# Routing from raw rows, activations beside the down product, and a tail in rows, in a fused decoder step

**Profile.** One profiled execution on the slowest core, in us unless ns is written; L12 is line 12 of the kernel. 1 busy time (PEld: TensorE's weight loads), 2 busy tenths in 40 slices (PEclk: granted clock), 3 DMA queues, 4 the chain that ended last, 5 costly groups with the idle time before them and its releaser, 6 DMA issues.

```text
span 1548.1 us, 21630 instructions
## 1 busy us (share of the span) xinstructions
PE 1448.5 (94%) x6983; PEld 679.9 (44%) x6983; DVE 634.1 (41%) x1394; ACT 294.4 (19%) x746; POOL 89.9 (6%) x74
## 2 busy tenths in 40 slices
PE   8998899999989899999999999999999999999994
PEld 6886686445855333333333333333333333333332
DVE  0497979997223322323323322322332232233225
ACT  1112012445100212121121121112112111211110
POOL 1255420000000000000000000000000000000000
PEclk9899998999998999999999999999999999999997
DMA  9699995992742799999999999999999999999991
GB/s 285 205 356 382 363 305 227 354 393 87 254 182 109 301 373 418 416 419 417 417 418 418 418 415 419 418 417 418 418 418 416 418 419 416 418 418 418 416 416 65
DMA packets 152337, 551.93 MB, mean 357 GB/s; under 512 B 21686, under 2 KB 63199, under 8 KB 117468
## 3 DMA queue, kind: packets, MB, share of 16 engines
q1 hardware_dynamic: 151294, 549.11, 89.9%
q10 hardware_dynamic: 1006, 2.37, 0.4%
HBM read 547.99 MB, written 4.40 MB: 357 GB/s over the span
## 4 chain that ended last, share of the span: by engine, by line
PE 51%; SPq 18%; DMA 16%; DVE 6%; DVEq 4%; issue 3%; ACT 2%; POOL 0%; ACTq 0%; POOLq 0%
PE pb L809 19%; SPq L332 16%; DMA ring<-in_w_gate_up 13%; PE pb L501 8%; PE pb L828 6%; PE pb L761 4%; DVEq L1182 3%; PE pb L792 3%; DMA ring<-in_w_down 1%; PE pb L817 1%; DVEq L1148 1%; DVE proj L1239 1%; PE pb L686 1%; DVE S_smp L1176 1%; PE pb L587 1%
## 5 line engine op out<-in xcount | busy, mean ns | idle before, releaser
L809 PE MATMUL pb<-ring,v_nat 128*64 128x512 f32 x2176 | 517.6, 603 | 16.2 <-DMA ring<-in_w_gate_up 12.6
L828 PE MATMUL pb<-ring,proj 128*64 128x512 f32 x1088 | 252.1, 601 | 16.8 <-DMA ring<-in_w_down 14.7
L809 PEld LDWEIGHTS pb<-ring,v_nat 128*64 128x64 f32 x2176 | 139.5, 137 | 276.0 <-issue 238.0
L501 PE MATMUL pb<-xT,ring 128*128 128x264 f32 x1024 | 236.0, 393 | 12.1 <-DMA ring<-in_w_in 11.3
L501 PEld LDWEIGHTS pb<-xT,ring 128*128 128x128 f32 x1024 | 196.9, 193 | 49.6 <-issue 11.5
L921 ACT COPY v_nat<-pb 128x512 f32<-128x512 f32 (+1 forms) x109 | 63.6, 586 | 695.8 <-PE pb L761 336.6
L1487 DVE TENSOR_TENSOR proj<-pb,asc 128x256 f32<-128x256 f32 x136 | 48.2, 417 | 346.8 <-PE pb L817 346.8
L828 PEld LDWEIGHTS pb<-ring,proj 128*64 128x64 f32 x1088 | 74.4, 138 | 188.8 <-issue 124.3
L1518 DVE TENSOR_TENSOR xT<-xT,pb 128x264 f32<-128x264 f32 x272 | 98.5, 424 | 67.1 <-PE pb L792 66.9
L761 PE MATMUL pb<-proj,v_nat 128*64 128x512 f32 x420 | 98.1, 602 | 0.6 <-DVE v_nat L1420 0.6
L1477 DVE COPY v_nat<-pb 128x512 f32<-128x512 f32 x34 | 23.5, 692 | 176.2 <-PE pb L809 176.2
(11 more groups left out here) (254 smaller groups left out, 959.0 us busy)
## 6 DMA issues: line engine op xcount, KB each, us to landing
ring<-in_w_gate_up SPq DMA_DIRECT2D x272, 1024.0 KB, 20.2
ring<-in_w_down SPq DMA_DIRECT2D x136, 1024.0 KB, 23.9
ring<-in_cache_k SPq DMA_DIRECT2D x64, 512.0 KB, 6.2
ring<-in_cache_v SPq DMA_DIRECT2D x64, 512.0 KB, 7.2
ring<-in_w_in SPq DMA_DIRECT2D x28, 1024.0 KB, 9.1
ring<-q_scratch SPq DMA_DIRECT2D x8, 512.0 KB, 8.5
ring<-in_w_attn_proj SPq DMA_DIRECT2D x4, 1024.0 KB, 11.6
ring<-in_w_conv_proj SPq DMA_DIRECT2D x4, 1024.0 KB, 5.0
```

The lines of the kernel that those rows point to most:

```text
L501: last = mm(pb[m % 2][:, 0:TOK], w[:, k, (m % 2) * P:(m % 2 + 1) * P], src[:, k, :], start=(k == 0), stop=(k == KT - 1))
L809: last = mm(pb[b][half * CAP:(half + 1) * CAP, :], lhs, ring[:, place, c0:c0 + 512], start=c == 0, stop=c == KT - 1)
L828: last = mm(pb[2][half * CAP:(half + 1) * CAP, :], act_buf[:, 2 * k + t, :], ring[:, place + k, c0:c0 + 512], start=k == 0 and t == 0, sto ...
```

**Starting point.**

- median of three runs: 1548.78 us (1546.21 to 1554.55)
- the profiled execution's own time: 1549.82 us
- its span in the profile: 1548.1 us
- TensorE busy: 1448.5 us, 94%
- VectorE busy: 634.1 us, 41%
- ScalarE busy: 294.4 us, 19%
- GpSimd busy: 89.9 us, 6%
- DMA: bytes, mean rate: 551.93 MB, 357 GB/s
- granted TensorE clock, mean: 0.976

**Task.**

```python
def trunk_layer(...):
    # proj = x @ w_in, split into q, k, v, forget logits, conv value, conv gate, two branch gates
    # attention over the prompt; attention of 8 samples over 1024 cached rows each
    # causal depthwise conv (width 31) -> layer_norm -> silu
    ...
    res = alpha * x + (sigmoid(g_attn) * (att @ w_attn_proj)
                       + sigmoid(g_conv) * (conv @ w_conv_proj)) @ w_out
    h = layer_norm(res, ln1_g, ln1_b)
    h = layer_norm(alpha * h + routed_experts(h, ...), ln2_g, ln2_b)

def routed_experts(x, w_router, b_router, w_gate_up, b_gate_up, w_down, b_down):
    logits = x @ w_router + b_router
    top_logits, top_idx = lax.top_k(logits, 4)
    # combine[t, e]: softmax of the four logits, 0 for the other experts
    for e in range(32):
        gu = x @ w_gate_up[e] + b_gate_up[e]
        gate = jnp.minimum(gu[:, :D_FF], 7.0)
        up = jnp.clip(gu[:, D_FF:], -7.0, 7.0)
        act = (up + 1.0) * gate * jax.nn.sigmoid(1.702 * gate)
        out = out + combine[:, e:e + 1] * (act @ w_down[e] + b_down[e])
```

**Patch.**

- Front: the forget logits and the samples' convolution sums are made by fewer and wider products in four partition groups, summed or turned in a second step.
- Loads: w_out goes into places 4 to 7 ahead of the weights of the convolution branch; the first item's chunks go to places 8 to 11 and then 0 to 3; the second item's last four chunks are issued right after the output product.
- Routing: the last tile's raw (not normed) residual is turned and multiplied with the router's weights, half of it between parts of the output product; mean and deviation are applied to the logits.
- Loop: an item's gate-up result is turned after the first chunk of its down product, and its activation is computed during that product, by reordered waits of VectorE and ScalarE (before: after the first gate-up chunk of the next item).
- End: the last two items are scattered as rows into the banks that the turned accumulator is in; the samples' norm is computed in columns; each half of a row tile is stored by itself.

The diff, cut to its core:

```diff
-            for w in (1, 2):
-                for c in range(4):
-                    load_w(proj_w[w][:, :, 256 * c:256 * (c + 1)], SEC + w, c)
-                    place = 4 * w + c
-                    sp.wait_ge(free[place], (K_USES + V_USES if place < 8 else V_USES) + 1)
-                    load_chunk(gate_up(0, 4 * (w - 1) + c), place)
+            for c in range(4):
+                sp.wait_ge(free[4 + c], K_USES + V_USES + 1)
+                sp.dma_start(ring[:, 4 + c, :].rearrange("p (k n) -> p k n", k=KT),
+                             proj_w[2][:, :, 256 * c:256 * (c + 1)]).then_inc(full[4 + c], 16)
+            for c in range(4):
+                load_w(proj_w[1][:, :, 256 * c:256 * (c + 1)], SEC + 1, c)
+                sp.wait_ge(free[8 + c], V_USES + 1)
+                load_chunk(gate_up(0, c), 8 + c)
+            for c in range(4):
+                sp.wait_ge(free[c], SEC + 3)
+                load_chunk(gate_up(0, 4 + c), c)
 
             sp.wait_ge(sem["out_mm"], 5)
-            with sp.Fori(1, E) as e:
+            for c in range(4, 8):
+                load_chunk(gate_up(1, c), c)
+            for k in range(4):
+                sp.wait_ge(sem["weights_used"], 4 + (k + 1))
+                load_chunk(dn_v[0, k, :, :, :], KT + k)
+            for c in range(4):
+                sp.wait_ge(sem["weights_used"], 8 + (c + 1))
+                load_chunk(gate_up(1, c), c)
+            with sp.Fori(2, E) as e:
...
+            pe.wait_ge(sem["forget_loaded"], 32)
+            for k in range(KT):
+                q = 32 * (k % 4)
+                last = mm(pb[6][q:q + 32, 0:TOK], wf[:, k, :], xT[:, k, :], start=k < 4, stop=k >= 4)
+            last.then_inc(sem["small_part"], 1)
+            pe.wait_ge(sem["params_loaded"], 16 * 14)
+            pe.wait_ge(sem["smp_products"], 1)
+            for i in range(2):
+                for half in range(2):
+                    q = 32 * (2 * i + half)
+                    last = mm(pb[7][q:q + 32, :], blk[0:SR, :], state_nat[:, i, 512 * half:512 * (half + 1)],
+                              start=True, stop=True)
+            last.then_inc(sem["small_part"], 1)
             pe.wait_ge(sem["proj_used"], 2 + 8)
...
-            pe.wait_ge(sem["smp_products"], 1)
-            for k in range(KT):
-                for i in range(2):
-                    c0 = k * NS + 4 * i
-                    last = mm(pb[7][:, c0:c0 + 4], state_nat[:, i, k * P:(k + 1) * P], blk[0:SR, :],
-                              start=True, stop=True)
+            pe.wait_ge(sem["small_copied"], 1)
+            for t, (r0, n) in enumerate(TILES):
+                last = mm(pb[6][0:n, t * H:(t + 1) * H], logit_sb[:, r0:r0 + n], head_sum[:, :],
+                          start=True, stop=True)
+            last.then_inc(sem["logit_mm"], 1)
+            pe.wait_ge(sem["small_copied"], 2)
+            for j in range(4):
+                last = tr(bank(7, 4)[:, j, :], conv_part[:, j * P:(j + 1) * P], ident[:, :])
             last.then_inc(sem["smp_conv_mm"], 1)
-
-            pe.wait_ge(sem["forget_loaded"], 32)
-            pe.wait_ge(sem["x_copied"], 2 * NT)
-            for t, (r0, n) in enumerate(TILES):
-                for k in range(KT):
-                    last = mm(pb[6][0:n, t * H:(t + 1) * H], xT[:, k, r0:r0 + n], wf[:, k, :],
-                              start=(k == 0), stop=(k == KT - 1))
-            last.then_inc(sem["logit_mm"], 1)
             with pe.Fori(1, 3) as s:
...
+            def turn_raw(half):
+
+                pe.wait_ge(sem["raw_done"], half + 1)
+                pe.wait_ge(sem["yT_copied"], 4)
+                for k in range(4):
+                    c0 = (4 * half + k) * P
+                    last = tr(bank((0, 7)[half], 4)[:, k, :], h_nat[:, 1, c0:c0 + P], ident[:, :])
+                last.then_inc(sem["y1_turned"], 1)
+
+            def route(t, half=None):
+
+                if half is None:
+                    pe.wait_ge(sem["yT_copied"], 2 * ORDER.index(t) + 2)
+                else:
+                    pe.wait_ge(sem["yT_copied"], 5 + half)
...
+            last_half(range(0, 4))
+            turn_raw(0)
             route(0)
-            for k in range(4, KT):
-                last = mm(pb[6][:, :], mT[:, k, P:2 * P], out_rhs(k, 1), start=False, stop=k == KT - 1)
-            last.then_inc(sem["out_mm"], 1)
+            last_half(range(4, 6))
+            route(1, 0)
+            last_half(range(6, 7))
             ranks(0)
+            last_half(range(7, 8)).then_inc(sem["out_mm"], 1)
 
             def gather_tiles(tiles):
 
                 for t in tiles:
                     for half in range(2):
                         last = mm(pb[3][half * CAP:(half + 1) * CAP, :], sel[:, t, :],
-                                  h_nat[:, t, half * 512:(half + 1) * 512], start=t == 2, stop=t == 1)
+                                  y_rows_1[t][:, half * 512:(half + 1) * 512], start=t == 2, stop=t == 1)
                 return last
 
-            turn_rows(1)
-            route(1)
             pe.wait_ge(sem["sel_ready"], 1)
-            gather_tiles((2, 0))
-            ranks(1)
+            gather_tiles((2,))
+            turn_raw(1)
             pe.wait_ge(sem["sel_ready"], 2)
+            gather_tiles((0,))
+            route(1, 1)
+            ranks(1, own=False)
+            ranks(1, others=False)
+            pe.wait_ge(sem["sel_ready"], 3)
             gather_tiles((1,)).then_inc(sem["gather_mm"], 1)
...
                 gate_up(i, 7, 7)
-                down(i, KT)
+                down(i, KT, range(0, 1))
+                turn_gate_up(i + 1)
+                down(i, KT, range(1, 4))
...
+            with pe.Fori(2, n_items - 1) as i:
                 step(i)
-
-            turn_gate_up(n_items)
+            step(n_items - 1, last=True)
+
+            down(n_items, 0, range(0, 1), 1)
+            turn_sums(1)
             turn_columns(n_items - 2)
-            pe.wait_ge(sem["selT_copied"], n_items - 1)
-            pe.wait_ge(sem["out_copied"], n_items - 1)
-            scatter(n_items - 2, range(4))
-            pe.wait_ge(sem["scatter_added"], n_items * KT + (2 - KT))
-            down(n_items, 0)
+            down(n_items, 0, range(1, 2), 1)
+            scatter_rows(n_items - 2, False)
             turn_columns(n_items - 1)
-            pe.wait_ge(sem["selT_copied"], n_items)
-            pe.wait_ge(sem["out_copied"], n_items)
-            scatter(n_items - 1, range(4))
-
-            for t, (r0, n) in enumerate(TILES):
-                pe.wait_ge(sem["scatter_added"], n_items * KT + 2)
-                for k in range(KT):
-                    last = tr(bank(2 * t + k // 4, 4)[0:n, k % 4, :], accT[:, k, r0:r0 + n], ident[:, :])
-                last.then_inc(sem["y_turned"], 1)
+            down(n_items, 0, range(2, 4), 1)
+            scatter_rows(n_items - 1, True)
+
+            pe.wait_ge(sem["smp8"], 1)
+            mm(pb[7][:, 0:KT * NS], onesm, smp_cols, start=True, stop=True).then_inc(sem["sums8_mm"], 1)
+            pe.wait_ge(sem["smp8"], 2)
+            mm(pb[7][:, KT * NS:2 * KT * NS], onesm, squares8, start=True, stop=True).then_inc(sem["sums8_mm"], 1)
+            pe.wait_ge(sem["smp8"], 3)
+            for k in range(KT):
+                last = tr(bank(k // 4, 4)[0:NS, k % 4, :], smp_cols[:, k, :], ident[:, :])
+            last.then_inc(sem["sums8_mm"], 1)
...
+            place_rows(2).then_inc(sem["sel_ready"], 1)
             choose(0)
-            place_rows(2)
+            place_rows(0).then_inc(sem["sel_ready"], 1)
             residual(1, 1, 5)
-            normalise(1)
-            place_rows(0).then_inc(sem["sel_ready"], 1)
+            spread(P, 2)
+            fence()
+            stt(nmr, mv[:, 0:1], -1.0, rstd, ALU.mult, ALU.mult)
+            fence()
+            stt(shift_1, weight_sum, nmr, br_row, ALU.mult, ALU.add)
+            fence()
             choose(1)
+            ts(y_rows_1[1], h_nat[:, 1, :], mv[:, 0:1], rstd, ALU.subtract, ALU.mult).then_inc(sem["y1_done"], 1)
             place_rows(1).then_inc(sem["sel_ready"], 1)
-            v.tensor_copy(counts, pb[5][:, 3 * E:4 * E])
+            dve.wait_ge(sem["rank_mm"], 4)
...
+            gate_and_up(2, item(1)[0])
+            activations(2)
+            def step(i, last=False):
                 e, c = item(i - 1)
-                gate_and_up(i, e)
                 scatter_columns(i, e, c)
-                activations(i)
                 add_scattered(i - 2, range(4))
-                gather_columns(i + 2)
+                if not last:
+                    gather_columns(i + 2)
+                e, c = item(i)
                 copy_gate_up(i, i * PLACES + KT)
+                gate_and_up(i + 1, e)
+                activations(i + 1)
+
+            with dve.Fori(2, n_items - 1) as i:
+                step(i)
+            step(n_items - 1, True)
...
+            def statistics(t):
+                dve.wait_ge(sem["nat_mm"], 4 + t)
```

(142 more changed lines are left out.)

197 lines of the change are left out of this document (123 added, 74 removed).

**Effect.** Change in run time: -1.5%.

| | before | after |
|---|---|---|
| median time, us (4 runs each) | 1549.84 | 1527.70 (1525.17 to 1528.03) |
| ratio, 95% interval | | 0.9854 [0.9836, 0.9873] |
| span of the profiled execution, us | 1548.1 | 1523.4 |
| TensorE busy, us | 1448.5 | 1437.7 |
| VectorE busy, us | 634.1 | 630.0 |

The change made the kernel about 22 us faster by the medians and 24.7 us by the two profiled executions.

A forecast was written before the change was run, and what follows sets the result against it. The prediction took the weight stream as the bound: its gap-free start, its bytes, and what follows its last byte. Savings of 14 (tail) + 10 (start) + 5 (front) = 29 us took 1549 to 1520 us, range 1509 to 1535.

The forecast's parts named there:

- 14 at the tail: After the last weight byte: early activation saves near 11 us, row scatter and interleaved norm perhaps 3 more.
- 10 at the start of the weight stream: Before the gap-free stream: 5 us of w_out waiting gone, 6 less up to the first item's product; counted as 10.
- 5 in the front: Narrow products of 12.8 us become about 5, forget logits come earlier; 5 of 8 us counted, later stages partly DMA- and VectorE-bound.
- The weight stream sets the loop's pace, so the new order inside it is worth nothing: Item loop: DMA at 418 GB/s, TensorE busy 287.9 of 300 us; reordering activations there is worth nothing in itself.
- The wait for w_out: Before the first item: 5 us of waiting for w_out go away.
- The shorter routing: Output product's end to first item's product: 20 us become 14, with turning and routing half moved ahead, norm on logits.
- the microsecond that the prediction took off for them: Stream's start: item 0 skips waiting for the second item's gather, partly used up by chunk-by-chunk ring freeing; start counted as 10.
- 11 for the early activation: Tail: with the last item's activation ready early, the final down product ends sooner after the last byte, saving near 11 us.
- 3 for row scatter and interleaved norms: Tail: the row scatter and interleaved norm save perhaps 3 us more.
- the final product ends about 2 us after the last byte: Tail: final down product, with activation ready early, ends about 2 us after the last byte, estimated near 1512.6 us before.
- the step that carries a saving on TensorE through a stage that DMA and VectorE pace: Front: 5 of 8 us saved there are counted as reaching the end, though later stages are partly bound by DMA and VectorE.

**Why the prediction held in time, and which of its steps missed.**

The prediction gave 1520 us, within 1509 to 1535, and the changed kernel takes 1527.7: a gain of 22.1 us where 29 were forecast as 14 at the tail, 10 at the start of the weight stream and 5 in the front. The main cause of the gain (24.7 us between the profiled executions) is two shortened stretches at the two ends of the weight stream. The stretch from the end of the convolution branch's projection to the first item's product shrank from 64.5 to 52.3 us, and the one from the last down chunk of the last item but one to the end from 43.5 to 31.9 us. Between them lies the loop, 997.8 us before and 998.6 after, at 418 GB/s in both.

**The weight stream sets the loop's pace, so the new order inside it is worth nothing: right.** With TensorE's old order put back inside the loop the kernel took 1526.5 us and the loop 998.0 us. TensorE has about 4% to spare there, 288.4 of 300 us busy.

**The stream's start, 10 us predicted: 2 us too low, 12.2 us less up to the first item.** The wait for w_out was counted as 5 us. With w_out loaded late again the kernel took 1532.2 us and the stretch grew by 7.6, because the wait costs twice: after 5.7 us without work TensorE was granted 0.50 of its clock, and the samples' product took 6.37 us instead of 3.66. The term that was left out is the clock. The Trainium skill, page "TensorE: Matmul & The Clock Gate", Part 1 on the clock gate, section "What's actually happening", says that the array's clock is 1.2 GHz when it has been idle and 2.4 GHz when it has been busy. The windows around this product agree, with 0.50 behind that wait and 1.00 in the changed kernel. The shorter routing was estimated at 6 us; the way from the end of the output product to the first item shrank from 20.0 to 12.8 us, and with the last tile normed before it is turned the kernel took 1532.2 us and the stretch grew by 5.6. The router product and the gather that stand there alone again ran at 0.50, so part of this too is the clock. Even in the changed kernel TensorE is at 0.50 from 487 to 496 us. Undone one at a time, the two give 13.2 us, 1 more than the whole 12.2; the new places of the first two items' chunks were not undone by themselves, and nothing here shows that they brought anything, or cost the microsecond that the prediction took off for them. Behind these two late starts the loop was 2.0 and 0.7 us shorter, inside the 2.4 us by which it varies anyway, so nothing of the start was shown to be given back.

**The tail, 14 us predicted as 11 for the early activation and 3 for row scatter and interleaved norms: the sum was 2.5 us too high, and the split was wrong.** The step that failed reads that with the activation ready the final product ends about 2 us after the last byte. Before, the last byte landed about 8 us behind the last down chunk of the last item but one (1504.65 to 1512.6). In the changed kernel it lands at about 1499.5, again 8 us behind (an estimate from the transfer rates of the windows there), and the product ends at 1506.35, 6.9 us behind it. Between them TensorE's program has the row scatter of the last item but one (1.92 + 0.79 us) and a turn (0.52 us) between the second and third chunk, and two chunks of 1.8 us each behind them. In the kernel before, the product ended 13.2 us behind the last byte (1525.8 - 1512.6), so both parts together saved 6.3 us up to here, not 11, and another 5.3 us from there to the end (22.35 to 17.05), where 3 were counted. Each part by itself: with the last item's turn late again the kernel took 1532.4 us and the last stretch grew by 6.0; with the column scatter and serial norms back it took 1533.4 us and the stretch grew by 7.6. In the old tail, then, the early activation is worth only 43.5 - 39.6 = 3.9 us, since the final product waits there 6.2 us for the scatter of the last item but one; with the late activation, rows and norms are worth 43.5 - 38.0 = 5.5 us. Each part is worth 2.1 us more beside the other, the early activation never 11 and rows and norms never as little as 3.

Here too the clock is part of it. Windows of the kernel before, over its final down product, and the same product in its loop (start us, us, what):

```profile
1512.00:1516.00 4.00, 2.13 (x8) 1.14 (x8) 3.22 (x9) 0.00 (x0) 0.00 (x0) 0.50 0.21 84
1516.00:1521.00 5.00, 4.79 (x12) 1.52 (x14) 0.07 (x1) 0.00 (x0) 0.00 (x0) 0.50 0.01 3
1521.00:1526.00 5.00, 5.00 (x24) 1.50 (x20) 0.00 (x0) 0.22 (x1) 0.00 (x0) 0.99 0.00 0
...
551.91 6.87 PE pb L828 x32
```

The product had begun at half clock after VectorE's work on the activation and took 9.55 us for 32 matmuls; in the loop 32 of the same take 6.87 us. The changed kernel keeps TensorE in work from chunk to chunk, and its windows from 1499 to 1506 us show 1.00; its four final chunks take 7.42 us together. The 2.7 us, like the 2.7 us behind the w_out wait, could have been foreseen from the profile before: there a matmul of 512 columns has a median of 1.06 us in the samples' product, and 0.59 us in the down products.

**The front, 5 of 8 us predicted: missed.** TensorE does go on to the second section 9.8 us earlier (57.7 to 47.9), but the branch's projection ended only 1.8 us earlier in the profiled executions, within a spread of 5 us for identical code. With the narrow products put back the kernel took 1528.0 us beside 1527.7, which leaves room for a gain of a few microseconds, hardly for 5. What failed is the step that carries a saving on TensorE through a stage that DMA and VectorE pace. The waits for w_in up to 240 us were 10.0 us without the lead, against 15.2 with it (12.5 to 16.9 over the six kernels that have it). Those loads stand in one queue with the loads of key pages, whose buffers VectorE frees behind its own and GpSimd's products, and GpSimd's first product on the keys starts at 56.7 us in the kernel before and the changed one, since it waits for the queries' way through HBM. That this is the whole explanation was not shown: the waits for w_in account for 5.2 us of the 9.5.

So 5 us for a front of which nothing measurable came, 2.5 too much for the tail and 2.2 too little for the start made a sum of 29 us where the profiled executions show 24.7 and the medians 22.1; the first stretch (1.8 us less) and the loop (0.8 more) stay inside their own spreads. The time lies in the range because the range, 11 us down and 15 up from the forecast, is wide beside these errors, and not because each term was right.

**What to carry to other kernels.**

Where a stream of loads paces a long loop, look for time only ahead of its gap-free start and behind its last byte, and read each from the chain: what is saved on an engine inside the paced part, or in an earlier stage that loads pace, does not reach the end. Before pricing the removal of a wait, look at the product behind it: here the products behind two pauses of TensorE, before w_out and before the final down product, ran in part at half clock and took 2.7 us longer than their equals elsewhere. Two tasks that must both be done before a last product have to be priced together, as the early activation was worth 3.9 us with the old scatter ahead of the product and 6.0 us with the new one.

**What the runs showed of the hardware.**

- The moment at which the first part ends moved by 5 us (440.2 to 445.3 us) among six kernels whose code up to there is identical, while the stretch behind it, up to the first item, repeated to 0.1 us in the four of them that left it alone. A change of a few us in that part is not to be read from one profile.
- Products of few weight columns overlap in four groups of 32: 16 matmuls of 264 columns for the forget logits took 1.03 us in the changed kernel's chain, 64 ns each, though each lasts 387 ns (median); with 128 weight columns, 55 matmuls of 264 columns took 12.40 us, 225 ns each. Before, the same logits took 48 narrow matmuls and 7.39 us, at half clock. The Trainium skill, page "TensorE: Matmul & The Clock Gate", section "Why this matters for your kernels", says that outputs placed at different groups of 32 partitions use different column groups of the array, and gives 2.38 times for three such tiles of 512 columns. The first of these rows agrees, with 3.5 times for four:

```profile
42.23 1.03 PE pb L546 x16
43.27 0.86 PE pb L553 x8
44.13 0.98 PE pb L558 x8
```

- TensorE can be busy without a break and still be granted half its clock. In the kernel before, from 48 to 57 us, it made only the narrow products of 4 and 16 columns (the window from 48 to 51 us stands below); in the changed kernel the windows from 42 to 56 us show 1.00. The Trainium skill, page "TensorE: Matmul & The Clock Gate", section "What's actually happening", has the clock set by how busy the array has been recently. Read as busy time alone, this would give the upper clock, 2.4 GHz, in both kernels; the measurement decides.

```profile
48.00:51.00 3.00, 3.00 (x16) 3.00 (x15) 0.00 (x0) 0.21 (x1) 0.00 (x0) 0.50 1.08 355
```

- Weights came from HBM at 418 GB/s for 900 us without a break, 580 to 1480 us, in all eight kernels.
